# A two-layer hybrid trunk on eight cores: the mixed stage by two-head items on alternating row halves, and layer 1's shift and scale made in the output projection

**Profile.** How to read it: one execution, slowest core, us unless ns; L and a number is a source line. 1 busy time by engine, 2 the same in 40 slices (tenths; PEclk the granted TensorE clock), 3 DMA queues, 4 the chain that set the end, 5 groups by cost and what they waited for, 6 DMA issues and landing times.

```text
span 2419.8 us, 47309 instructions; the slowest of 8 cores (2384.9 to 2419.8 us)
## 1 busy us (share of the span) xinstructions
PE 1795.2 (74%) x12244; PEld 997.3 (41%) x12244; DVE 1300.7 (54%) x3754; ACT 1298.7 (54%) x2959; POOL 939.6 (39%) x1224
## 2 busy tenths in 40 slices
PE   4399989990688898888374883499967278875647
PEld 1254444540355454444342441255545145443523
DVE  0166766763466657767582221267775246575732
ACT  1476767752566665667451221577756556564511
POOL 1134443455355546667304111134452235575101
PEclk8699999995577766666577996699989555555569
DMA  8434433316433322330515877433333711213267
GB/s 284 140 86 93 122 102 94 103 59 187 129 115 102 96 84 77 113 104 23 167 40 190 264 260 250 143 94 99 97 113 114 199 48 52 60 40 84 73 195 240
DMA packets 181142, 298.51 MB, mean 123 GB/s; under 512 B 27330, under 2 KB 133316, under 8 KB 175444
## 3 DMA queue, kind: packets, MB, share of 16 engines
q1 hardware_dynamic: 160324, 222.68, 31.1%
q0 software_dynamic: 20560, 72.79, 9.4%
HBM read 209.54 MB, written 85.89 MB: 122 GB/s over the span
## 4 chain that ended last, share of the span: by engine, by line
PE 51%; DMA 16%; issue 8%; DVE 7%; ACT 7%; POOL 5%; SPq 4%; POOLq 1%; ACTq 0%; DVEq 0%
PE psb L604 18%; PE psb L1203 7%; PE psb L1799 5%; DMA work<-Ymix 5%; PE psb L1221 4%; DMA work<-wp 4%; PE psb L1289 3%; DMA work<-xin 3%; ACT work L1326 2%; PE psb L586 2%; POOL work L1538 2%; PE psb L1262 1%; DMA work<-X 1%; POOL work L1515 1%; ACT work L659 1%
## 5 line engine op out<-in xcount | busy, mean ns | idle before, releaser
L604 PE MATMUL psb<-work 128*128 128x512 bf16 (+2 forms) x2752 | 600.2, 378 | 15.8 <-ACT work L669 15.6
L604 PEld LDWEIGHTS psb<-work 128*128 128x128 bf16 x2752 | 272.2, 99 | 321.1 <-issue 34.7
L1326 ACT ACTIVATE work<-psb 128x512 bf16<-128x512 f32 (+2 forms) x668 | 308.3, 543 | 58.5 <-PE psb L1203 57.3
L1203 PE MATMUL psb<-work 64*128 64x256 bf16 (+1 forms) x1324 | 261.7, 346 | 98.0 <-DMA work<-Gs 73.0
L1203 PEld LDWEIGHTS psb<-work 64*128 64x128 bf16 x1324 | 133.5, 118 | 231.9 <-issue 192.2
L1402 DVE TENSOR_TENSOR work<-work 128x256 bf16<-128x256 bf16 (+2 forms) x288 | 127.9, 461 | 177.5 <-ACT work L1326 176.3
L1515 POOL TENSOR_TENSOR work<-work 128x512 bf16<-128x512 bf16 (+1 forms) x180 | 166.0, 941 | 101.1 <-ACT work L1326 100.5
L1799 PE MATMUL psb<-work 128*128 128x512 bf16 x800 | 191.7, 396 | 0.0
L1221 PE MATMUL psb<-work 128*128 128x65 bf16 x2300 | 145.5, 230 | 57.4 <-POOL work L1515 26.6
L875 POOL TENSOR_TENSOR work<-work 128x384 f32<-128x384 f32 x54 | 59.5, 1102 | 318.4 <-DVE work L798 318.4
L586 PE MATMUL psb<-keep,work 128*128 128x128 f32 x544 | 79.9, 294 | 135.6 <-ACT work L651 112.8
(11 more groups left out here) (170 smaller groups left out, 3585.6 us busy)
## 6 DMA issues: line engine op xcount, KB each, us to landing
work<-xin SPq DMA_DIRECT2D x68, 512.0 KB, 5.7
work<-X SPq DMA_DIRECT2D x50, 512.0 KB, 4.5
work<-wp SPq DMA_DIRECT2D x16, 1552.0 KB, 9.0
work<-ada_w SPq DMA_DIRECT2D x24, 1024.0 KB, 5.7
X<-work POOLq DMA_DIRECT2D x34, 512.0 KB, 6.7
work<-Aqkv SPq DMA_DIRECT2D x53, 256.0 KB, 3.0
work<-Ymix SPq DMA_DIRECT2D x50, 256.0 KB, 4.6
Gs<-work POOLq DMA_DIRECT2D x12, 1024.0 KB, 5.7
```

What stands on the lines that cost most here:

```text
L604: mm = e.matmul(ps[2 + m % 4][:, 0:hi - lo], lhsT=p.hT[i % 3][:, q, :], rhs=p.W[:, q, lo:hi], start=(q == 0), stop=(q == 7))
L1203: mm = e.matmul(bank[:, col:col + (hi - lo) * 128], lhsT=T[pslot(kt // 2)][j, 2 + hg, kt % 2 * 128:kt % 2 * 128 + 128], rhs=T[pslot(it.p)] ...
L1326: e.activation(out=v.PT[b % 8][:, 0:w], in_=ps[(it.s0 + k) % 3][:, 0:w], func=AF.Exp).then_inc(t.ex.sem, 1)
```

**Timings so far.**

| | before |
|---|---|
| time, median of 3 runs | 2444.84 us (2426.50 to 2485.06) |
| the profiled execution's own time | 2421.3 us |
| its span (slowest core) | 2419.8 us; cores 2384.9 to 2419.8 us |
| mean granted TensorE clock, slowest core | 0.757 of full speed |
| TensorE matmul / weight load busy | 1795.2 us / 997.3 us |
| VectorE / ScalarE / GpSimd busy | 1300.7 us / 1298.7 us / 939.6 us |

**Computes.**

```python
def hybrid_layer(x, ctx, c, c_ctx, ...):
    shift_l, scale_l, gate_l = jnp.split(jax.nn.silu(c) @ ada_w + ada_b, 3, axis=-1)     # ada_w: 1024 x 3072
    h_l = rms_norm(x, norm_w) * (1.0 + scale_l[:, None, :]) + shift_l[:, None, :]
    pl = split_proj(h_l @ w_in)                            # the same for ctx, with c_ctx
    a_l, a_c = gla_mixer(...)     # A: gated linear attention, 4 heads, both directions, chunked scan
    b_l = fourier_mix(pl['b_v'], fnet_w)                   # B: FFT over tokens and channels
    c_l, c_c = swa_mixer(...)     # C: window of 128 each side + 256 context, 4 heads of 64, 2 key heads, sink
    d_l, d_c = na_mixer(...)      # D: 8 x 16 neighbourhood with bias + 256 context, 4 heads of 64
    y_l = jnp.concatenate([a_l * silu(a_g), b_l * silu(b_g), c_l * silu(c_g), d_l * silu(d_g)], -1) @ w_out
    x = x + gate_l[:, None, :] * y_l
    ...

# the scan of A, per direction, in chunks (the kernel takes 128 tokens a step):
cum = jnp.cumsum(ac, axis=2)                               # ac = log_sigmoid(lr @ dec_w + dec_b) / 16
inter = (qc * exp(cum)) @ s
intra = (scores of qc, kc with decay, causal) @ vc
s_new = exp(last)[..., None] * s + (kc * exp(last - cum)).T @ vc
```

**Change tried.**

- **Items.** An attention item is now two heads of C or of D. For each key block the two heads' score matmuls follow one another, the first from partitions 0 to 63, the second from 64 to 127, into two neighbouring banks; there are two such pairs of banks (0-1 and 2-3) instead of three single ones. One activation, one mask multiplication and one set of normalising instructions serve both heads. The exponentials go to seven buffers of 2x512 columns.
- **Order.** A slot of the list is laid out anew: the score chunks of one item stand apart, with phases of the scan between them, and the phases stand one slot further back (for example `ok` 4 instead of 3). The z of one step and the cum of the step before it are one unit (`zc`) in the one bank 5. The scan's rings hold 5 steps instead of 6.
- **Modulation.** Each layer's mixed stage makes its own gate, 4 blocks. The 8 blocks of layer 1's shift and scale are made in layer 0's output projection, in bank 7, which leaves five rotating banks there.

```diff
-NMOD = 16
-RING = 6
+NMOD = 4
+RING = 5
+NPT = 7
@@ attn_items
-            for h in range(4):
+            for hg in range(2):
                 for kind in 'cd':
@@ mix_units: one slot
         for t in range(slots):
+            chunk(0)
+            phase(('os', 5), ('fs', 5), ('qk', 2))
+            chunk(1)
+            mask()
+            phase(('at', 3), ('fe', 6))
+            if prev:
+                put('value', prev)
+            chunk(2)
+            mask()
+            if t < n or 0 <= t - 1 < n:
+                put('zc', (at(t), at(t - 1)))
+            phase(('fr', 5), ('q4', 2))
+            chunk(3)
+            mask()
+            phase(('ok', 4), ('y', 6))
+            mask()
-                if half == 0:
-                    todo = (('os', 4), ('fs', 4), ('fe', 5), ('cum', 1), ('at', 2), ('qk', 1))
-                else:
-                    todo = (('z', 0), ('q4', 1), ('ok', 3), ('fr', 4), ('y', 5))
...
@@ score_free
-        if s >= 3:
-            e.wait_ge(self.s.t.ex.sem, self.s.t.ex.at(l, s - 2))
-        return self.ps[s % 3]
+        if s >= 2:
+            e.wait_ge(self.s.t.ex.sem, self.s.t.ex.at(l, s - 1))
+        return self.ps4[:, s % 2 * 2:s % 2 * 2 + 2, :]
@@ pe_mix, score
-                for k, blocks in enumerate(it.banks):
-                    bank = self.score_free(e, l, it.s0 + k)
-                    for kt, col, lo, hi in blocks:
-                        mm = e.matmul(bank[:, col:col + (hi - lo) * 128],
+                bank = self.score_free(e, l, it.s0 + k)
+                for kt, col, lo, hi in it.banks[k]:
+                    for h in range(2):
+                        j = slice(h * 64, h * 64 + 64)
+                        mm = e.matmul(bank[:, h, col:col + (hi - lo) * 128],
                                       lhsT=T[pslot(kt // 2)][j, 2 + hg, kt % 2 * 128:kt % 2 * 128 + 128],
                                       rhs=T[pslot(it.p)][j, hg, lo * 128:hi * 128], start=True, stop=True)
@@ act_mix, score
-                    e.activation(out=v.PT[b % 8][:, 0:w], in_=ps[(it.s0 + k) % 3][:, 0:w], func=AF.Exp).then_inc(t.ex.sem, 1)
+                e.activation(out=v.PT[b % NPT][:, :, 0:w], in_=self.ps4[:, i:i + 2, 0:w], func=AF.Exp).then_inc(t.ex.sem, 1)
@@ pe_outp, layer 0 only, after each token tile
+    def pe_outp_mod(self, e, i):
+        q, r = divmod(i, 4)
+        if q >= 8:
+            return
+        if r < 3:
...
+            for k in ((0, 1, 2), (3, 4, 5), (6, 7))[r]:
+                mm = e.matmul(ps[7][0:2, 0:256], lhsT=self.scT[:, k, :], rhs=o.mblk[q % 2][:, k, :], start=(k == 0),
+                              stop=(k == 7))
...
+        else:
+            e.wait_ge(s.m_row.sem, s.m_row.at(0, q + 1))
+            for j in range(2):
+                mm = e.transpose(out=ps[7][:, 2 * j:2 * j + 2], in_=o.mrow[0:2, j * 128:(j + 1) * 128],
+                                 identity=self.ident_f[0:2, 0:2])
```

More of the change, by code:

```diff
@@ L151, in __init__ @@
         self.sems()
-        self.ps = [nc.alloc_psum_tensor("psb%d" % i, [128, 512], F32).ap() for i in range(8)]
+        bank = nc.alloc_psum_tensor("psb", [128, 8, 512], F32).ap()
+        self.ps4, self.ps = bank[:, 0:4, :], [bank[:, i, :] for i in range(8)]
         pt = nc.alloc_sbuf_tensor_at("keep", [128, (SBP - SB0) // 2], BF16, offset=SB0).ap()
@@ L314, in sems @@
         o.ld_w = [sig("o_ld_w%d" % i, 4, 16) for i in range(2)]
+        o.ld_m = [sig("o_ld_m%d" % i, [4, 0], 16) for i in range(2)]
+        o.m_mm, o.m_row, o.m_tp = sig("o_m_mm", [8, 0]), sig("o_m_row", [8, 0]), sig("o_m_tp", [8, 0])
         o.wd, o.wp = sig("o_wd", 8), sig("o_wp", [8, 0])
@@ L1013, in mix_units @@
         n, m = len(plan), len(items)
-        slots = n + 6
+        slots = n + 7
         at = lambda k: plan[k] if 0 <= k < n else None
@@ L1019, in mix_units @@
                 first.setdefault(self.na_of[it.p], it.n)
-        early = {max(0, i - 4): ty for ty, i in first.items()}
+        early = {max(0, i - 2): ty for ty, i in first.items()}
         units, i, score = [], 0, 0
         self.nscore = self.nscore if l else []
+        masked = []
         def put(what, x, k=0):
             u = NS()
-            u.what, u.x, u.slot, u.s = what, x, t, score
+            u.what, u.x, u.slot, u.s, u.k = what, x, t, score, k
             units.append(u)
-            return k
@@ L1029, in mix_units @@
-        for t in range(slots):
[L1030 to L1039, removed]
-                if half == 0:
-                    todo = (('os', 4), ('fs', 4), ('fe', 5), ('cum', 1), ('at', 2), ('qk', 1))
-                else:
-                    todo = (('z', 0), ('q4', 1), ('ok', 3), ('fr', 4), ('y', 5))
[L1044 to L1057, removed]
@@ new lines, in chunk, with mask, phase @@
+        def chunk(k):
+            nonlocal score
+            if cur and k < len(cur.banks):
+                if k == 0:
+                    cur.s0 = score
+                assert cur.s0 + k == score
+                put('score', cur, k)
+                score += 1
+                masked.append((cur, k))
+        def mask():
+            while masked:
+                x, k = masked.pop(0)
+                put('mask', x, k)
+        def phase(*todo):
+            for what, back in todo:
+                st = at(t - back)
+                if st is None or what in ('at', 'q4') and not st.full or what == 'os' and not st.first:
+                    continue
+                if what in ('fs', 'fe', 'fr', 'y') and not st.fin:
+                    continue
+                put(what, st)
@@ new lines, in mix_units @@
+        for t in range(slots):
+            cur = prev = None
+            if i <= m and t * (m + 1) >= i * slots:
+                if i in early:
+                    put('bias', early[i])
+                cur = items[i] if i < m else None
+                prev = items[i - 1] if i else None
+                i += 1
+            chunk(0)
[14 more added lines that the diff above has]
+            mask()
+            if t % 5 == 3 and t // 5 < 4:
+                put('mod', t // 5)
+                score += 1
+            if t % 5 == 0 and 1 <= t // 5 <= 4:
+                put('turn', t // 5 - 1)
+                score += 1
+                if t // 5 == 4:
+                    put('gate', 0)
@@ L1063, in mod_cols @@
     def mod_cols(q):
-        return (0, 2048 + q * 256) if q < 4 else (1, (q - 4) * 256)
+        return 2048 + q * 256
     def mix_moves(self, l):
         units, items = self.units[l], self.items[l]
-        slot = {(u.what, u.x if u.what in ('mod', 'turn', 'mask', 'scale') else u.x.n): u.slot for u in units}
+        slot = {(u.what, u.x if u.what == 'mod' else u.x.n): u.slot for u in units
+                if u.what in ('mod', 'value', 'ok', 'y')}
         pairs = sorted({it.p for it in items})
@@ L1091, in mix_moves @@
             moves.append((done[1] + 2, 'mask', 2))
-        if l == 0:
-            for q in range(NMOD):
-                moves.append((slot['mod', q - 1] + 1 if q else -7, 'mod', q))
+        for q in range(NMOD):
+            moves.append((slot['mod', q - 1] + 1 if q else -7, 'mod', q))
         moves.sort(key=lambda x: x[0])
@@ L1215, in pe_mix @@
                     e.wait_ge(t.mp.sem, t.mp.at(l, it.np))
[L1216 to L1223, removed]
@@ L1224, in pe_mix @@
-                mm.then_inc(t.pv.sem, 1)
[L1225 to L1254, removed]
@@ new lines, in pe_mix @@
+                for h in range(2):
+                    V, hv = (v.CV, it.hg) if it.kind == 'c' else (v.DV, 2 * it.hg + h)
+                    for qi in range(2):
+                        bl = [(k, b) for k, blocks in enumerate(it.banks) for b in blocks if b[2] <= qi < b[3]]
+                        o0 = (h * 2 + qi) * 66
+                        for n, (k, (kt, col, lo, hi)) in enumerate(bl):
+                            c0 = col + (qi - lo) * 128
+                            mm = e.matmul(ps[4][:, o0:o0 + 65], lhsT=v.PT[(it.pt0 + k) % NPT][:, h, c0:c0 + 128],
+                                          rhs=V[pslot(kt // 2)][:, kt % 2, hv * 66:hv * 66 + 65],
+                                          start=(n == 0), stop=(n == len(bl) - 1))
@@ new lines, in pe_mix @@
+                mm.then_inc(t.pv.sem, 1)
+            elif u.what == 'zc':
+                st, pr = u.x
+                zg = ps[5]
+                if pr:
+                    if pr.before:
+                        e.wait_ge(g.ee.sem, g.ee.at(l, pr.n))
+                        if pr.before.f:
+                            e.wait_ge(g.kt.sem, g.kt.at(l, pr.before.f))
+                    self.a_ready(e, l, pr)
+                    e.wait_ge(g.lo.sem, g.lo.at(l, pr.n + 1))
+                if st:
+                    c, d = st.c, st.d
+                    e.matmul(zg[:, 0:128], lhsT=a.LRx[:, c * 128:(c + 1) * 128], rhs=a.Wx[:, d * 128:(d + 1) * 128],
+                             start=True, stop=False)
```

(78 more changed lines are left out.)

179 lines of the change are left out of this document (84 added, 95 removed).

**Predicted.** TensorE was taken to bound both mixed stages. Layer 0's loses 80 to 85 us, layer 1's 20, the output projection gains 20 to 25: net about 80 less than about 2425, so 2350 us, range 2270 to 2435.

**After the run.** New time over old: 1.026, so slower.

The changed kernel takes 2499.09 us (median of 4 runs, 2495.65 to 2525.93) against 2441.99 us for the kernel before (4 runs). The ratio is 1.026, 95% interval 1.019 to 1.033. The ratio leaves out executions in which the cores of one die show a lower granted clock than the others and take some per cent longer. The prediction was 2350 us, range 2270 to 2435.

The account below looks back on a forecast made before the run.

Parts of the forecast that it names:

- Scores on alternating halves save 35 to 40%: Score matmuls, both mixed stages: overlapping row halves save about 65 us in layer 0 and 35 in layer 1, of 261.7 us.
- TensorE bounds both mixed stages: Mixed stages: TensorE busy 457 of 545 us and 239 of 300; about 120 us less work gives 80 to 85 in layer 0.
- The danger that the forecast named: Scan slots: paired banks and single decay bank make TensorE wait 1 us in each of 120; 2465 us, no separate chance.
- Twelve blocks fewer save layer 0's mixed stage 58 us: Layer 0's mixed stage: twelve of the 16 modulation blocks, 78 us of matmuls in all, leave it, 58 us less.
- Four blocks cost layer 1's mixed stage 20 to 26 us, and it still ends 20 us shorter: Layer 1's mixed stage: gains 35 us, pays 23 for modulation, wins back some idle time; 20 us less.
- The output projection grows by 20 to 25 us: Layer 0's output projection: eight modulation blocks move in, 128 matmuls at some 220 ns, about 25 us.
- Half as many exponentials save ScalarE 50 us: ScalarE exponentials: halving them saves the fixed part, about 0.15 of each 0.54 us, some 50 us, not on the path.

**Why the prediction was wrong.**

It forecast about 80 us less and the kernel took 2.6%, about 63 us, more. Of these 143 us, 113 lie in the two mixed stages and 26 in layer 0's output projection.

The main cause that no gain came is a loop through the other engines that less work on TensorE hardly shortens: zc on TensorE, decays and logits on ScalarE, their low part (what remains of the logits after rounding) and behind it Q4 (the decayed queries spread over the four heads) on GpSimd, then the `at` product that reads Q4, the values and the next zc on TensorE. With GpSimd's Q4 product moved ahead of zc's low part, and nothing else, the two mixed stages fell by 91 us together and the kernel to 0.988 of the time before. The main cause of the measured loss is the move of the modulation: with it alone undone the kernel took 1.011 of the time before instead of 1.026, and the three stages 42 us less.

- **"Scores on alternating halves save 35 to 40%": right.** They hold TensorE 157 us instead of 262, 119 ns each instead of 198, 40% less.
- **"TensorE bounds both mixed stages", so about 120 us less work gives 80 to 85 us in layer 0: this is the step that failed.** TensorE's busy time there fell from 457 to 371 us and the stage by 13 us. Its share of 84% before had been read as a bound. With the scores of both heads on one half of the rows, TensorE had 120 us more to do over both layers and the mixed stages took 40 us longer: in the changed kernel, TensorE time in the scores is worth a third of its length. The loop sets the slot, 7.0 us round in the slot looked at, and TensorE waits 114 us for Q4 in layer 0's stage, where it had waited 10 us.
- **The loop was there before the change, and the change made it slower in one place.** In the kernel before, Q4 stood behind z's low part too, and a slot looked at took 6.4 us round; TensorE had enough work to fill most of it. With z and cum in one unit, the low part ends 3.5 us after the unit starts instead of 2.4 us. The median from one z to the next in layer 0 stayed (7.05 and 7.09 us), so what was taken from TensorE went into its wait. The order could be read from the two lists: `z` before `q4` in the old one, `zc` before `q4` in the new one, and `at` with the values ahead of the next z.
- **The danger that the forecast named, waits of TensorE for ScalarE at 1 us a slot, was close.** The wait for Q4 alone is 1.7 us in each of layer 0's 68 slots. It was laid on the paired score banks and the single decay bank. The score banks count for little: TensorE waited for them 23 us in layer 0, against 13 before. The single decay bank is why z and cum are one unit, and so has its part in the longer way to the low part; no run undoes it by itself.
- **Q4's place.** The Trainium skill, "TensorE: Matmul & The Clock Gate", section "Architectural detail: the array is 16× 32×32, not 1× 128×128", calls GpSimd's queue strictly first in, first out. The trace agrees: in the slot looked at, Q4's input was ready 7.8 us before the low part ended, GpSimd stood idle for 4.6 us of these, and Q4 started only behind the low part. The move of Q4 was worth 91 us. The granted clock in layer 0's stage rose with it from 0.59 to 0.68; how much of the 91 us that gives is not shown.
- **"Twelve blocks fewer save layer 0's mixed stage 58 us": mis-sized.** Put back into the changed kernel they cost it 21 us. The 58 us were the blocks' own TensorE time (4.9 us a block). With them back, TensorE's busy time in the stage was 402 us instead of 371, only 31 more, while the granted clock was 0.66 instead of 0.59, and a part of these 31 us fell into waits. What they cost in the kernel before was not measured.
- **"Four blocks cost layer 1's mixed stage 20 to 26 us, and it still ends 20 us shorter": wrong.** It grew by 23 us. The blocks account for 13 of them (364.7 against 351.3 with the modulation put back); the other 10 are the rest of the change, with which the stage gained nothing there: with Q4 moved it takes 331.0 us.
- **"The output projection grows by 20 to 25 us": mis-sized by half, for want of the loads.** It grew by 48.5 us. The forecast priced only the products, and those a little low: 128 at 220 ns are 28 us and not 25, and they measured 31.5 us. With seven of eight products left out the stage was still at 249 us; with the same loads in quarters behind each step's tiles it fell to 228 us. So 27 us are the place of the 1 MB loads in the queue, ahead of the token tiles; the other 21 us, near the forecast, are what products, bytes and the bank that was given up cost together.
- **The loads' place.** The Trainium skill, "DMA: Bandwidth & Descriptors", section "Queues, rings and completion order", says that on each DMA engine the descriptors are taken in the order of the ring. The trace agrees: a tile issued right behind a 1 MB load landed after 10.2 us, against a median of 5.7, and kept TensorE waiting 5.33 us.
- **"Half as many exponentials save ScalarE 50 us": mis-sized, and off the path.** They fell from 308 to 294 us. The forecast took the fixed part from the length of one (543 ns); by busy time over count one cost 461 ns before and a double one costs 881. The exponentials of the kernel before overlapped: 668 of 543 ns each are 363 us, and they held ScalarE for 308.
- **The sum.** Put together: output projection +48, layer 1's mixed stage +23, layer 0's mixed stage -13, the rest +4, against a forecast of +23, -20, -83 and 0.

What stays open: the kernel with both Q4 and the modulation moved was not tried, nor the unit Q4 moved in the kernel before, which had it in the same place; so how much of the 91 us the kernel before could have had is not known. That the mixed stages' new form with the old modulation is 8 and 10 us slower than the old form is measured (597.8 against 590.0, 351.3 against 341.3); that the longer way to the low part makes these 18 us is likely and not shown. The granted clock in the mixed stages also changed, from 0.67 to 0.59 in layer 0 and from 0.51 to 0.61 in layer 1, and no run takes that effect by itself.

**What to carry to other kernels.**

Before work on the busiest engine is priced at its full time, follow one round of the steady state across all engines, in the kernel before as well: every in-order queue adds edges that the data do not have, and an operand whose input is ready should not stand behind one whose input is not. A 1 MB prefetch with slack goes behind the small loads that the next step needs, in pieces. A busy share is no price: taking 86 us from an engine that was busy 84% of a stage shortened the stage by 13 us, and giving the changed kernel's TensorE 120 us more cost 40.

**What the runs showed of the hardware.**

**Issue order of the halves.** With the scores of a chunk written as head 0, head 0, head 1, head 1 (head 0 on partitions 0 to 63, head 1 on 64 to 127), the matmuls of the two halves overlapped as well as when they alternated. Four wide score matmuls on TensorE in the run with head after head, then in the run with all on one half:

```profile
810.36 0.61 PE L1237 MATMUL psb<-work 64*128 64x256 bf16 x4 [0.53 <-ACT work L1364]
```

```profile
811.71 1.03 PE L1237 MATMUL psb<-work 64*128 64x256 bf16 x4
```

In the changed kernel, too, four take 0.61 us. Inside one such group the starts lay 0, 9, 165 and 197 ns after the first with head after head, and 0, 6, 165 and 193 ns when alternating. The Trainium skill, "TensorE: Matmul & The Clock Gate", section "Part 3: Packing small matmuls — row/col tiling", states that matmuls start and end in program order; that would put the third matmul beside the second and the fourth alone, three steps instead of two. The measurement decides: two steps. Groups of eight show it more strongly: the last start lay 619 ns after the first with head after head, 618 ns when alternating, and 1467 ns with all eight on one half. The trace does not name the half of a single matmul, so where the order is changed is not shown.

**The granted clock after a wait.** After the wait of 5.33 us above, the sixteen products took 4.96 us instead of 3.62, and the granted clock over 1386 to 1392 us was 0.66, a mix of the lower of its two levels (1.2 of 2.4 GHz) and the full one; over the next 6 us it was 1.00. The same came in the kernel before, after a wait of 2.75 us and with no 1 MB load ahead (granted clock 0.72 over 1385 to 1391 us):

```profile
1385.47 0.61 PE L1782 MATMUL psb<-keep,work 128*128 128x128 bf16 x8 [2.75 <-DMA work<-Ymix]
1385.91 5.30 PE L1799 MATMUL psb<-work 128*128 128x512 bf16 x16
```

It did not come after a longer wait in the changed kernel (granted clock 1.00 over 1360 to 1367 us):

```profile
1361.17 0.61 PE L1837 MATMUL psb<-keep,work 128*128 128x128 bf16 x8 [3.68 <-DMA work<-Ymix]
1361.61 3.62 PE L1854 MATMUL psb<-work 128*128 128x512 bf16 x16
```

So a wait of TensorE can cost more than its own length, and the length of the wait alone did not decide it.
